# Row-to-column turn of two normalised activations: VectorE block transposes and partition-quarter transfers in place of TensorE transposes

**Profiler page.** The page is one execution under the profiler, slowest core; times in us unless marked ns, Lnnn a source line. Parts: engine busy times, 40 slices in busy tenths (PEclk is TensorE's granted clock), DMA queues, the critical chain, the costliest instruction groups (busy, mean ns, idle before and its releaser), DMA issues.

```text
span 953.7 us, 16664 instructions
## 1 busy us (share of the span) xinstructions
PE 937.7 (98%) x6807; PEld 848.9 (89%) x6807; DVE 647.9 (68%) x1083; ACT 451.9 (47%) x836; POOL 169.7 (18%) x198
## 2 busy tenths in 40 slices
PE   9999999999989999999999999999999999999998
PEld 8899888998868877889888999999999999888887
DVE  7627888776676455661665999999999999435321
ACT  6634454648466335463664345444444446333310
POOL 0061101104654241000001042222222220000000
PEclk9999999999999999999999999999999999999999
DMA  8624243221104066043822422222222223413221
GB/s 299 230 80 144 69 154 90 71 70 46 45 4 134 2 225 213 14 164 115 321 96 66 177 91 89 82 77 75 81 86 90 89 89 124 172 45 110 67 99 55
DMA packets 73820, 103.69 MB, mean 109 GB/s; under 512 B 2577, under 2 KB 53905, under 8 KB 73361
## 3 DMA queue, kind: packets, MB, share of 16 engines
q1 hardware_dynamic: 73744, 102.63, 32.2%
HBM read 92.27 MB, written 10.35 MB: 108 GB/s over the span
## 4 chain that ended last, share of the span: by engine, by line
PE 89%; DVE 5%; ACT 3%; issue 1%; POOL 1%; DMA 1%; SPq 0%; ACTq 0%; DVEq 0%; POOLq 0%
PE bank L1198 8%; PE bank L1199 8%; PE bank L1200 8%; PE bank L533 7%; PE bank L535 7%; PE bank L534 7%; PE bank L495 6%; PE bank L497 5%; PE bank L496 5%; PE bank L463 4%; PE bank L559 2%; PE bank L561 2%; PE bank L560 2%; PE bank L588 1%; PE bank L483 1%
## 5 line engine op out<-in xcount | busy, mean ns | idle before, releaser
L2141 DVE TENSOR_TENSOR wlo<-wraw,whi 128x2048 fp32r<-128x2048 f32 (+1 forms) x56 | 126.1, 2252 | 103.8 <-ACT whi L1591 94.5
L1591 ACT ACTIVATE whi<-wraw 128x2048 fp32r<-128x2048 f32 (+1 forms) x58 | 109.3, 1885 | 100.0 <-PE bank L535 72.9
L495 PE MATMUL bank<-hhi,whi 128*128 128x320 f32 x352 | 116.1, 330 | 0.0
L497 PE MATMUL bank<-hhi,wlo 128*128 128x320 f32 x352 | 108.7, 309 | 0.0
L496 PE MATMUL bank<-hlo,whi 128*128 128x320 f32 x352 | 108.7, 309 | 0.0
L495 PEld LDWEIGHTS bank<-hhi,whi 128*128 128x128 f32 x352 | 66.2, 188 | 4.7 <-issue 3.8
L496 PEld LDWEIGHTS bank<-hlo,whi 128*128 128x128 f32 x352 | 66.2, 188 | 2.8 <-issue 2.2
L497 PEld LDWEIGHTS bank<-hhi,wlo 128*128 128x128 f32 x352 | 66.1, 188 | 0.0
L533 PE MATMUL bank<-whi,hhi 128*128 128x512 f32 x150 | 58.4, 389 | 0.0
L534 PE MATMUL bank<-wlo,hhi 128*128 128x512 f32 x150 | 58.4, 389 | 0.0
L535 PE MATMUL bank<-whi,hlo 128*128 128x512 f32 x150 | 58.3, 389 | 0.0
(11 more groups left out here) (489 smaller groups left out, 2684.3 us busy)
## 6 DMA issues: line engine op xcount, KB each, us to landing
wraw<-in_w_in SPq DMA_DIRECT2D x13, 1024.0 KB, 5.3
wraw<-in_w_gate SPq DMA_DIRECT2D x11, 1024.0 KB, 5.2
wraw<-in_w_up SPq DMA_DIRECT2D x11, 1024.0 KB, 5.2
wraw<-in_w_down SPq DMA_DIRECT2D x10, 1024.0 KB, 5.1
kTs<-in_cache_sb_k SPq DMA_DIRECT2D x8, 512.0 KB, 4.5
vraw<-in_cache_sb_v SPq DMA_DIRECT2D x8, 512.0 KB, 5.0
wraw<-in_w_mix_out SPq DMA_DIRECT2D x4, 1024.0 KB, 6.0
kmT<-in_cache_mem_k SPq DMA_DIRECT2D x8, 512.0 KB, 6.1
```

The costliest lines, as they stand in the source:

```text
L495: T.matmul(o, wh[:, k, cs], hhi[:, k, hs], start=(k == 0), stop=False)
L497: ins = T.matmul(o, wl[:, k, cs], hhi[:, k, hs], start=False, stop=(k == KD - 1))
L1591: V(wv(whi, i), wv(wraw, i), ACT.Copy).then_inc(s["w_hi_ready"], 1)
L2141: V.tensor_tensor(wv(wlo, i), wv(wraw, i), wv(whi, i).bitcast(F32), ALU.subtract)\
```

**Starting point.**

| | before |
|---|---|
| median of runs | 955.31 us |
| profiled execution, its own time | 955.39 us |
| its span | 953.7 us |
| PE busy | 937.7 us, 98% |
| DVE busy | 647.9 us, 68% |
| ACT busy | 451.9 us, 47% |
| DMA, q1 | 102.63 MB, 32.2% of 16 engines |
| share of PE in the chain that ended last | 89% |
| residual add, 128x512, DVE L2516 | 0.684 us each, 30 of them |

**Task.**

```python
def rmsnorm(x, g): ...                     # x * rsqrt(mean(x^2) + eps) * g
x = x + y @ w_mix_out                      # mixer's output projection ("out")
h = rmsnorm(x, norm_mem_g)                 # norm2
qm = rmsnorm((h @ w_mq)..., mq_norm_g)     # memory queries ("mq")
...
x = x + o @ w_mo                           # memory output ("mo")
h = rmsnorm(x, norm_ffn_g)                 # norm3
... silu(dwconv3(h @ w_gate)) * (h @ w_up) @ w_down
```

**Change tried.** VectorE transposes the 32x32 blocks of the scaled tile into a new buffer (`tn2`, `tn3`). ScalarE then issues sixteen transfers of 32 partitions x 256 floats a tile, SBUF to SBUF, into `hraw2` or `hraw3`, which ends with features on partitions. The high and low parts are cut from there, each in one instruction of 128x1024, in place of two of 128x512 from PSUM. The waits and the order of some steps move with it; the memory queries' first block is now done in two halves of 320 tokens.

```diff
+        TURNS = 16 * 16
+        def rows_turned(eng, kind, n):
+            eng.wait_ge(s[f"rows_turned{n % 2}"], TURNS * (...))
...
-                for t in ((0, 1) if n == 2 else (n - 1,)):            # PE
-                    turn_rows("norm2", t, xn2[t % 2], t + 1)
...
-            across(("mq", 0), B_MQ[0], hhi, hlo)
+            memory_rows("mk", B_MK, 1, mk_banks)
+            pe.wait_ge(s["h_lo_ready"], 3)
+            across_half(("mq", 0), B_MQ[0], 0)
+            pe.wait_ge(s["h_lo_ready"], NT)
+            across_half(("mq", 0), B_MQ[0], 1)
...
             sample_values()
-            turn_norm3(0)
+            mem_out(3)
             turn_sample_values()
-            mem_out(3)
-            turn_norm3(1)
-            mem_out(PT, 0)
-            turn_norm3(2)
-            mem_out(PT, 1)
-            turn_norm3(3)
+            mem_out(PT)
+            pe.wait_ge(s["h_lo_ready"], NT + 3)
             across_half(("gate", 0), B_GU[0][0], 0)
-            turn_norm3(4)
             across_half(("up", 0), B_GU[0][1], 0)
+            pe.wait_ge(s["h_lo_ready"], NT + NT)
...
+            def turn_rows(kind, n):                                   # ACT
+                src, dst, at = NORMS[kind]
+                e.wait_ge(s["tn_ready"], at + n + 1)
+                for a in range(4):
+                    for b in range(4):
+                        nc.scalar.dma_start(dst[n % 2][QT * b:QT * b + QT, 256 * a:256 * a + 256],
+                                            src[n % 2][QT * a:QT * a + QT, 256 * b:256 * b + 256]).then_inc(s[f"rows_turned{n % 2}"], 16)
...
             def norm_hi(kind, n):
-                hi_part(kind, n, hhi[:, :, n * P:(n + 1) * P])
+                _, raw, at = NORMS[kind]
+                rows_turned(e, kind, n)
+                V(by_feature(hhi, n), by_token(raw[n % 2]), ACT.Copy).then_inc(s["h_hi_ready"], 1)
...
             for n in range(NT):                                       # ACT, norm2
                 if n == PT:
                     cut_hi(B_MK[0])
                     cut_hi(B_MK[1])
+                if n >= 2:
+                    norm_hi("norm2", n - 2)
                 square_rows(n, 7, "out", junk2)
                 if n >= 1:
-                    norm_hi("norm2", n - 1)
+                    turn_rows("norm2", n - 1)
+            norm_hi("norm2", PT - 1)
+            cut_hi(B_MQ[0])
+            turn_rows("norm2", PT)
             norm_hi("norm2", PT)
-            cut_hi(B_MQ[0])
             cut_hi(B_MQ[1])
...
+                if i == PT:                                           # ACT, norm3
+                    turn_rows("norm3", 0)
             square_rows(2, 12, "mo", junk3)
...
+            turn_rows("norm3", 1)
             norm_hi("norm3", 0)
+            turn_rows("norm3", 2)
+            norm_hi("norm3", 1)
             om_part(PT)
-            norm_hi("norm3", 1)
             square_rows(3, 12, "mo", junk3)
             norm_hi("norm3", 2)
+            turn_rows("norm3", 3)
             square_rows(4, 12, "mo", junk3)
             cut_hi(27)
+            turn_rows("norm3", 4)
             norm_hi("norm3", 3)
...
+                V.transpose(tn[n % 2][:, :], xn[n % 2][:, :].rearrange("p (k b c) -> p b k c", k=KD, b=4)).then_inc(s["tn_ready"], 1)
...
             for n in range(NT):                                       # DVE, norm2
                 if n == PT:
                     cut_lo(B_MK[0])
+                if n >= 2:
+                    norm_lo("norm2", n - 2)
                 add_res("out", 1, n)
                 if n == PT:
                     cut_lo(B_MK[1])
                 scaled_rows("norm2", n, 7, gmem, xn2)
-                if n >= 1:
-                    norm_lo("norm2", n - 1)
+            cut_lo(B_MQ[0])
+            norm_lo("norm2", PT - 1)
             norm_lo("norm2", PT)
-            cut_lo(B_MQ[0])
...
             norm_lo("norm3", 0)                                       # DVE, norm3
+            scaled_rows("norm3", 2, 12, gffn, xn3)
+            norm_lo("norm3", 1)
             om_part(PT)
-            scaled_rows("norm3", 2, 12, gffn, xn3)
             add_mem(3)
-            norm_lo("norm3", 1)
```

More of the change, by code:

```diff
@@ L163, in hybrid_step @@
         xn2 = [at(f"xn2{n}", [P, D_MODEL], R3 + 34816 + 4096 * n) for n in range(2)]
+        tn2 = [at(f"tn2{n}", [P, D_MODEL], R3 + 4096 * n) for n in range(2)]
+        tn3 = [at(f"tn3{n}", [P, D_MODEL], R3 + 4096 * n) for n in range(2)]
+        hraw2 = [at(f"hraw2{n}", [P, D_MODEL], MEMV - 4096 + 4096 * n) for n in range(2)]
+        hraw3 = [at(f"hraw3{n}", [P, D_MODEL], R5 + 3328 + 4096 * n) for n in range(2)]
         junk2 = at("junk2", [P, D_MODEL], R3 + 43008)
@@ L222, in hybrid_step, with by_token, by_feature @@
         nA = keep("nA", [P, HEADS])
+        NORMS = {"norm2": (tn2, hraw2, 0), "norm3": (tn3, hraw3, NT)}
+        QT = P // 4
+        TURNS = 16 * 16
+        def rows_turned(eng, kind, n):
+            eng.wait_ge(s[f"rows_turned{n % 2}"], TURNS * (n // 2 + 1 + (0 if kind == "norm2" else (NT + 1 - n % 2) // 2)))
+        def by_token(t):
+            return t[:, :].rearrange("p (a k t) -> p k a t", a=4, k=KD)
+        def by_feature(t, n):
+            return t[:, :, n * P:(n + 1) * P].rearrange("p k (a t) -> p k a t", a=4)
         def lane(name, *dims):
@@ L264, in hybrid_step @@
             "eps_ready", "ident_ready", "consts", "small_loaded", "gains_loaded", "w_first", "w_first_lo", *[f"x_loaded{n}" for n in range(X_PARTS)], "ones_ready", "xhi_ready", "xlo_ready", "sqx_ready", "sqs_ready", "rx_ready",
-            "hf_ready", "hhi_ready", "hlo_ready", "mrow_loaded", "memT_loaded", "mem_hi", "mem_lo", "mk_rstd", "pz_ready", "rstd_ready", "xn_ready", "h_hi_ready",
+            "hf_ready", "hhi_ready", "hlo_ready", "mrow_loaded", "memT_loaded", "mem_hi", "mem_lo", "mk_rstd", "pz_ready", "rstd_ready", "xn_ready", "tn_ready", "rows_turned0", "rows_turned1", "h_hi_ready", "h_lo_ready",
             "w_hi_ready", "w_lo_ready", "w_lo_dve", "w8_ready", "add4_ready", "kstep", "conv_done", "cq_zeros", "sig_ready", "silu_done", "sq_ready",
@@ L569, in rows_tiles @@
                             ends[i] = ("bank", (name, half, NT - 1))
[L571 to L579, removed]
             def scores(n):
@@ L1147, in mem_out @@
                     rows_tiles("mo", half, B_MO[half], lambda h, k: (omhi[:, k, :], omlo[:, k, :]), (n,))
-            def turn_norm3(n):
-                turn_rows("norm3", n, xn3[n % 2], NT + n + 1)
             ring[0] = "all"
@@ L1167, in _ @@
             sample_values()
-            turn_norm3(0)
+            mem_out(3)
             turn_sample_values()
-            mem_out(3)
-            turn_norm3(1)
-            mem_out(PT, 0)
-            turn_norm3(2)
-            mem_out(PT, 1)
-            turn_norm3(3)
-            for n in range(3):
-                for g in range(2):
-                    evacuated(pe, ("norm3", n, g))
+            mem_out(PT)
+            pe.wait_ge(s["h_lo_ready"], NT + 3)
             across_half(("gate", 0), B_GU[0][0], 0)
-            turn_norm3(4)
             across_half(("up", 0), B_GU[0][1], 0)
-            for n in range(3, NT):
-                for g in range(2):
-                    evacuated(pe, ("norm3", n, g))
+            pe.wait_ge(s["h_lo_ready"], NT + NT)
             across_half(("gate", 0), B_GU[0][0], 1)
@@ L1544, in _ @@
             ins.then_inc(s["pz_ready"], 1)
-            for n in range(3):
-                for g in range(2):
-                    evacuated(pool, ("norm3", n, g))
+            pool.wait_ge(s["h_lo_ready"], NT + 3)
             for k in range(2):
@@ L1599, in rstd @@
                 V(stat[:, 2, col:col + n], stat[:, 1, col:col + n], ACT.Exp, scale=-0.5).then_inc(s[sem], 1)
[L1601 to L1604, removed]
+            def turn_rows(kind, n):
[5 more added lines that the diff above has]
+                                            src[n % 2][QT * a:QT * a + QT, 256 * b:256 * b + 256]).then_inc(s[f"rows_turned{n % 2}"], 16)
             LN_EXP = "natural_log_exp_and_others"
@@ L2145, in _ @@
                 V.memset(t[:, 0:PAD], 0.0)
[L2146 to L2153, removed]
             def hidden(k):
@@ L2520, in scaled_rows @@
                 dve.wait_ge(s["rstd_ready"], {"norm2": 1, "norm3": 1 + NT}[kind] + n)
-                if n >= 2:
-                    filled(dve, (kind, n - 2, 1))
                 V.scalar_tensor_tensor(out=xn[n % 2][:, :], in0=xres[:, n, :], scalar=stat[:, 2, base + n:base + n + 1],
                                        in1=g[:, :], op0=ALU.mult, op1=ALU.mult).then_inc(s["xn_ready"], 1)
+                tn, _, at = NORMS[kind]
+                dve.wait_ge(s["xn_ready"], at + n + 1)
+                if n >= 2:
+                    rows_turned(dve, kind, n - 2)
+                V.transpose(tn[n % 2][:, :], xn[n % 2][:, :].rearrange("p (k b c) -> p b k c", k=KD, b=4)).then_inc(s["tn_ready"], 1)
             def norm_lo(kind, n):
```

(10 more changed lines are left out.)

**Effect.** Slower: a run takes 9.5% more time than it did.

The changed kernel takes 1046.6 us (median of 4 runs, 1044.5 to 1048.19) beside 955.46 us before (now also of 4 runs): ratio 1.0955, 95% interval 1.0942 to 1.0968, or 91 us more.

What follows compares the result with a forecast made beforehand. TensorE was taken to bound both stretches where the change acts. 955.3 us plus 29 lost in norm2 and 22 in norm3, removed transposes already contained, gave 1006 us; the prediction named 1004 us, range 970 to 1026.

Steps and rivals of the forecast that it cites:

- what is removed: In both norm stretches, 80 transposes leave TensorE, about 10.4 us, all on the path that sets the end.
- the loop: In norm2, copy, low part, add, square to rstd, issues and landing make a turn of 13.1 us against TensorE's 5.4 us.
- the price of an issue: On ScalarE, each issue costs 0.38 us, taken from the sync queue as an estimate; sixteen make 6.1 us a tile.
- the two stretches: Norm2, through the query block, loses 29 us; norm3, up to the second gate half, loses 22 us more.
- The other side: If ScalarE issues cost hundredths of a microsecond and landings hide behind matmuls, 945 us; chance of faster 0.05.

**Why the prediction was right in direction and short by half in size.**

**Main cause.** The kernel became 91 us slower because ScalarE has to issue sixteen transfers for each of ten tiles, at 0.61 us each and 10.1 to 13.4 us a tile, in line with the squares, high copies and weight cuts that TensorE waits for. With one transfer a tile of the same bytes in the same order the kernel took 965.07 us instead of 1046.6, with four 981.31; with the 160 issues alone added to the kernel before it took 1036.8 instead of 955.5.

**Right: what is removed.** The prediction took 80 transposes, 10.4 us, off TensorE. They are gone; but PE's busy time is 164.4 us between 385 and 640 us where it was 162.2 in the same part of the work before, because slower matmuls (below) took most of the saving back.

**Right: the loop.** It said that high copy, low part, residual add, square and then the transfers of the next tile close a circle that is longer than the 5.4 us in which TensorE makes a tile, and that weight cuts standing behind it stop TensorE. The trace shows this turn, and TensorE's longest idle time, 38.55 us, ends with the low cut of the memory-key weights, whose high cut waited until ScalarE had issued a set. Without the issues and the landing a turn is 4.5 us; 4.7 had been expected.

**Wrong: the price of an issue.** This is the step that failed. The prediction set one issue at 0.38 us, so 6.1 us a tile and, with 2.3 us of landing, 13.1 us a turn. Measured were 0.61 us, with gaps 0.64, so 10.1 us of issues, 1.3 us of landing behind them and 16.0 us a turn. The 0.38 us was the smallest of eight issues in a row on the sync queue of the kernel before, whose median was 0.80 us; the measured price lies between the two. With a single transfer a tile ScalarE's issues took 0.47 us, in sets of sixteen 0.61. Of the chain that ended last some 79 us are issues; at the predicted price they would be 79 x 0.38 / 0.64 = 47 us. The 32 us between, an estimate, are most of the 42.6 by which 1004 fell short.

**Wrong in consequence: the two stretches.** The first block of the memory queries was to end 29 us later; it ended near 480.6 us where before it ended near 434.6, 46 us later. For the stretch of the third norm 22 us were forecast, up to the second half of the first gate block; that half starts 88.5 us later than before, so this stretch added 42. The two forecasts sum to 1006 us, and 1004 was named without a reason for the difference.

**Not counted: the clock of TensorE.** In the first 4 to 5 us after each of the four longest holes its granted clock is 0.50 to 0.57 of full speed, that is mostly at the level of 1.2 GHz; before each it had sat idle for 9 to 39 us. Its first matmuls run slower; 128x512 ones after the hole of 38.55 us start 0.43 us apart, later ones 0.23:

```profile
441.95 0.63 PE L1026 MATMUL bank<-whi,mlo 128*128 128x512 f32 x1
442.38 0.63 PE L1024 MATMUL bank<-whi,mhi 128*128 128x512 f32 x1
...
449.01 0.39 PE L1025 MATMUL bank<-wlo,mhi 128*128 128x512 f32 x1
449.23 0.39 PE L1026 MATMUL bank<-whi,mlo 128*128 128x512 f32 x1
```

Four such groups took 2.4, 2.8, 2.6 and 1.6 us longer than the same matmuls before, 9.4 us together. That agrees with the Trainium skill, "TensorE: Matmul & The Clock Gate", section "Part 1: The HAM clock gate", which gives 1.2 GHz for the idle and 2.4 GHz for the busy state.

**Not counted: landings under a weight load.** In a calm stretch the last transfer of a set landed 1.9 us after its issue. While weight blocks of 1 MB came in from the sync queue, the high copy of the first tile waited until 405.85 us for issues that ended at 401.4, with the DMA engines 0.91 busy. The Trainium skill, "DMA: Bandwidth & Descriptors", section "Issuing engines are not separate DMA queues", says that transfers of all issuing engines run on the same 16 DMA engines and interleave; this case agrees, with 4.5 us of landing behind the last issue here and 1.3 in the calm stretch. The same section calls the time that starting a transfer takes on the issuing sequencer usually small beside the transfer itself; here one issue took 0.61 us and its landing 1.9, but a tile's sixteen issues in a row 10.1, and the measurement decides.

**The other side.** A time of 945 us, all hidden, was given as the strongest way to be wrong. Even with one transfer a tile the kernel stayed at 965 us: order, landing and a single issue cost about 20 us by estimate, more than the 10.4 us that the transposes were worth.

**What to carry to other kernels.**

Count the transfers that an engine has to issue, not their bytes, and charge each to that engine's program at the price of issues in a row: here sixteen cost ScalarE 10 us a tile though its busy share fell from 47% to 43%. Compare the chain that replaces the work, issues, landing and order together, with the bounding engine's work for a tile: here even 7.7 us, with one transfer a tile, stood against 5.4 us of TensorE, and the kernel gained nothing. Where only another queue's issues are on record, carry their minimum and their median as bounds: here 0.38 and 0.80 us enclosed the 0.61 that was measured, and the minimum alone gave a loss half as large as the real one.

**What the runs showed of the hardware.**

An issue on ScalarE's queue cost 0.61 us for 32 rows of 1 KB and 0.62 us for 128 rows of 1 KB in sets, and 0.47 us alone for 128 rows of 4 KB: nearly independent of what it moves. A set of sixteen is a solid 10.14 us on that queue while the DMA engines' share is 0.17 (410.37 to 420.5 us). One set took 13.43 us: its last six issues, 599.2 to 606.3 us, took 1.0 to 1.5 us each while weight blocks and the stored residual kept the DMA engines full (share 1.05). Whether that is the cause is not shown; another single issue, near 552 us, took 1.47 us at a share of 0.15. The block transpose by VectorE was cheap, 1.25 us for 128x1024, and is not part of the loss.
